# A two-block transformer kernel: the context's lane moves from the gate and up stage into the attention stage, with an order for each engine

**Profiler page.** One profiled execution on the slowest core, in us unless ns is written; L12 is line 12 of the kernel. 1 busy time (PEld: TensorE's weight loads), 2 busy tenths in 40 slices (PEclk: granted clock), 3 DMA queues, 4 the chain that ended last, 5 costly groups with the idle time before them and its releaser, 6 DMA issues.

```text
span 1351.0 us, 13067 instructions
## 1 busy us (share of the span) xinstructions
PE 1004.6 (74%) x5454; PEld 582.0 (43%) x5454; DVE 523.5 (39%) x995; ACT 292.5 (22%) x467; POOL 29.0 (2%) x38
## 2 busy tenths in 40 slices
PE   0796888899989999899997766555465555566585
PEld 0585667777666787687873211111111111111131
DVE  6876577687544498578663100000000000000001
ACT  2322344452242333562341100000000000000000
POOL 0001000000000000100110000000000000000000
PEclk9797798899989999899997867788867778766888
DMA  9796221567634469233269999999999999999996
GB/s 387 319 382 246 96 76 63 193 257 277 249 122 158 156 232 357 94 125 125 94 270 431 427 430 430 432 429 430 431 432 429 432 427 433 430 431 431 428 432 270
DMA packets 41147, 415.16 MB, mean 307 GB/s; under 512 B 4928, under 2 KB 4928, under 8 KB 7808
## 3 DMA queue, kind: packets, MB, share of 16 engines
q1 hardware_dynamic: 38304, 405.75, 73.2%
q10 hardware_dynamic: 2784, 8.57, 1.8%
HBM read 413.26 MB, written 1.05 MB: 307 GB/s over the span
## 4 chain that ended last, share of the span: by engine, by line
PE 43%; DMA 42%; DVE 10%; ACT 3%; issue 1%; POOL 0%; DVEq 0%; SPq 0%
DMA ring<-in_w_egu 25%; DMA ring<-in_w_ed 13%; PE PS L658 8%; PE PS L660 8%; PE PS L659 8%; PE PS L959 4%; PE PS L1275 3%; DMA arena<-in_w_ed 2%; PE PS L567 2%; DVE ringR L1496 2%; DMA ring<-in_w_in 1%; PE PS L1337 1%; DVE arena L1368 1%; ACT ringR L2403 1%; DVE ring L1410 1%
## 5 line engine op out<-in xcount | busy, mean ns | idle before, releaser
L1275 PE MATMUL PS<-ring,arena 128*32 128x512 f32 (+1 forms) x1152 | 173.1, 736 | 108.5 <-DMA ring<-in_w_egu 108.4
L658 PE MATMUL PS<-ringR,arenaR 128*128 128x512 f32 (+1 forms) x520 | 213.5, 411 | 21.5 <-DVE arenaR L1479 19.9
L660 PE MATMUL PS<-ringR,arenaR 128*128 128x512 f32 (+1 forms) x520 | 206.8, 398 | 0.0
L659 PE MATMUL PS<-ringR,arenaR 128*128 128x512 f32 (+1 forms) x520 | 206.6, 397 | 0.0
L1496 DVE TENSOR_TENSOR ringR<-ring,ringR 128x2048 fp32r<-128x2048 f32 (+1 forms) x66 | 148.7, 2254 | 98.1 <-ACT ringR L2403 98.0
L1368 DVE SCALAR_TENSOR_TENSOR arena<-arena,PS 128x256 f32<-128x256 f32 (+2 forms) x68 | 33.2, 497 | 370.5 <-ACT arena L2840 363.3
L2403 ACT ACTIVATE ringR<-ring 128x2048 fp32r<-128x2048 f32 (+1 forms) x66 | 123.9, 1885 | 89.2 <-PE PS L660 56.7
L1275 PEld LDWEIGHTS PS<-ring,arena 128*32 128x32 f32 x1152 | 36.3, 129 | 236.1 <-DMA ring<-in_w_egu 174.9
L1337 PE MATMUL PS<-ring,arena 128*32 128x512 f32 x512 | 88.3, 826 | 55.5 <-DMA ring<-in_w_ed 54.9
L658 PEld LDWEIGHTS PS<-ringR,arenaR 128*128 128x128 f32 x520 | 99.1, 191 | 48.1 <-DVE arenaR L1479 20.5
L2840 ACT ACTIVATE arena<-PS 128x512 f32<-128x512 f32 (+1 forms) x12 | 6.7, 561 | 502.6 <-PE PS L1275 502.6
(11 more groups left out here) (343 smaller groups left out, 878.1 us busy)
## 6 DMA issues: line engine op xcount, KB each, us to landing
ring<-in_w_egu SPq DMA_DIRECT2D x48, 2048.0 KB, 35.7
ring<-in_w_ed SPq DMA_DIRECT2D x32, 2048.0 KB, 33.8
ring<-in_w_vad SPq DMA_DIRECT2D x40, 1024.0 KB, 6.9
ring<-in_w_egu SPq DMA_DIRECT2D x24, 1536.0 KB, 29.6
arena<-in_w_egu SPq DMA_DIRECT2D x16, 2048.0 KB, 35.5
ring<-in_w_in SPq DMA_DIRECT2D x22, 1024.0 KB, 4.9
ring<-in_w_gu SPq DMA_DIRECT2D x22, 1024.0 KB, 4.8
arena<-in_w_ed SPq DMA_DIRECT2D x11, 2048.0 KB, 32.4
```

What stands on the lines that cost most here:

```text
L658: mm(o, xh(k, t), hi[:, c], start=k == 0, stop=False)
L659: mm(o, xh(k, t), s.viewr[:, c], start=False, stop=False)
L660: i = mm(o, xl(k, t), hi[:, c], start=False, stop=k == nk - 1)
L1275: i = mm(PS[32 * ee:32 * ee + 32, b + a_, 0:fw], XEv[:, k, grp, 32 * ee:32 * ee + 32], wv[:, ee, a_, :], start=k == 0, stop=k == 7, tile_p ...
```

**Starting point.**

| | before |
|---|---|
| median of 3 runs, us | 1354.22 (1354.01 to 1354.99) |
| the profiled execution: span, us | 1351.0 |
| PE busy, us (share) | 1004.6 (74%) |
| DVE busy, us (share) | 523.5 (39%) |
| ACT busy, us (share) | 292.5 (22%) |
| DMA, mean GB/s | 307 |
| chain that ended last | PE 43%, DMA 42%, DVE 10%, ACT 3% |

**Reference program.**

```python
def first_block(x, c, ...):
    mod = (silu(c) @ w_ada + b_ada)                       # six rows: shift, scale, gate, twice
    h = _rms_norm(x, g_pre_mix) * (1 + sc_m) + sh_m
    y = _hybrid_mixer(h, ...)                             # sparse + latent attention, out projection
    x = x + ga_m * _rms_norm(y, g_post_mix)
    h = _rms_norm(x, g_pre_ffn) * (1 + sc_f) + sh_f
    x = x + ga_f * _rms_norm(_swiglu(h, w_gate_up, w_down), g_post_ffn)

def second_block(x, c, ctx, c_ctx, ...):
    hc = _rmsnorm(ctx, norm1_w) * (1 + mod_c[1]) + mod_c[0]
    ctx_states = _context_states(hc, ...)                 # needs ctx and c_ctx alone, nothing of x
    h = _rmsnorm(x, norm1_w) * (1 + mod[:, 1]) + mod[:, 0]
    x = x + mod[:, 2] * _token_mixer(h, ..., ctx_states)
    h2 = _rmsnorm(x, norm2_w) * (1 + mod[:, 4]) + mod[:, 3]
    x = x + mod[:, 5] * _expert_choice_ffn(h2, ...)
    return _rmsnorm(x, final_norm_w)

def _context_states(hc, ...):
    gk, gv, gz, rk, rv = columns of hc @ w_in             # 256, 512, 32, 512, 512 columns
    log_a = log_sigmoid(gz @ gate_w + gate_b) / 16
    states = gk^T v under the decays of log_a, rk^T rv under fixed decays, both directions
```

**Patch.** The context's lane "x" runs among the lanes of the attention stage; three of the eight ring slots hold its buffers until its last product. Each engine of that stage has an order of its own, and the loads have one too. The lane's products come two at a step. The gate and up stage keeps the lanes "g" and "f". Beside this, gate rows are made by transposes of a broadcast column, and the product z with its 32 columns runs in four strips of the array, in the context and in the second block's in projection.

```diff
-ATT, FFN = schedules()
+CTX_PLACES = (5, 6, 7)
+ATT_LOADS = ("a24 a25 w0 a26 w1 a27 a28 a29 a30 a31 x0 x1 x2 x3 x4 x5 x6 v18 v19 o0 o1 o2 o3").split()
+ATT_PE = ("p p f f p i c 1 f 0 i i f c f c d d f 1 d f 1 f c f d 1 f d 0 i i 0 f d 0 f 1 i i c 1 f d f 1 f 0 i i i i i i f c 0 i i x x 0 1 x x c 1 x x x x 1 x x x x x x x x 0 x i i 0 x 0 i i 1 c c c x 0 x 1 x 0 x 1 0 c x x x x x x x x 0 x 1 x 1 x x x 0 1 0 x x 1 x 0 c c 1 0 x c x o o o o o o o").split()
+ATT_DVE = ("p p p f f c d f f x 1 c d f f c d f f x 0 1 1 i i i i d c 1 f f d 0 0 c f f d 0 d 1 1 i i f f 1 i i i f f x x 0 0 c x 0 x c 1 1 c i i i x i i 1 i i x x 0 0 x 0 c x c i i x i i i x x 1 1 0 0 x x 0 1 c i i c i x 1 1 o 0 0 1 0 o x x c 1 1 0 0 x c x o o o o o").split()
+ATT_ACT = ("...").split()
...
+FFN = weave({"g": 0, "f": 0}, {"g": 23, "f": 2 * len(UNITS_FFN)}, {}, "gf", "gf")
...
-        hc, CX, pc, GZc, rl_, ul, stc, GAc = al(2048), al(2048), al(2048), al(256), al(8), al(8), al(4), al(16)
+        hc, CX, pc = (ring[:, SLOT * n:SLOT * n + SLOT] for n in CTX_PLACES)
...
+            if n == first_ctx:
+                before_ctx = [holder[x] for x in CTX_PLACES]
+                for x in CTX_PLACES:
+                    holder[x] = ("context", None)
...
+                free = range(KEPT) if n >= first_in2 else [x for x in range(NROT) if x not in CTX_PLACES or not first_ctx <= n < last_ctx]
...
             def gate_rows(q, bank):
                 for c in range(8):
-                    i = mm(PS[:, bank + c // 4, ...], gcol[:, 8 * q + c:8 * q + c + 1].broadcast_to([128, 128]), ident, start=True, stop=True)
+                    i = tr(PS[:, bank + c // 4, ...], gcol[:, 8 * q + c:8 * q + c + 1].broadcast_to([128, 128]))
...
+            def context():                        # in tensor(e); before, the same products stood in the gate and up stage
+                for k in range(0, 8, 2):
...
+                        for t in range(2):
+                            i = tr(PS[:, bk, ...], two(pc)[:, t, 128 * j:128 * j + 128])
+                    yield
+                def proj(n):
...
+                    for k in range(k0, k0 + kk):
+                        for t in range(2):
...
+                            i = mm(PS[:, 6 + t, 0:wc], hcv[:, k, 128 * t:128 * t + 128], s.view[:, (k - k0) * wc:(k - k0 + 1) * wc], start=k == 0, stop=k == 7)
...
+                        if k % 2 or kk == 4:
+                            yield
...
+                for k in range(8):
+                    j = k % 4
+                    i = mm(PS[32 * j:32 * j + 32, 6, 0:256], GZW[:, k, :], hcv[:, k, :], start=k < 4, stop=k >= 4, tile_position=(0, 32 * j))
...
-            lanes = {"p": prepare(), "f": adas(24, 32), "0": attention(0), "1": attention(1), "i": indexer(), "d": prepare_d(), "c": compress(), "o": out1()}
-            for k in ATT:
+            lanes = {"p": prepare(), "f": adas(24, 32), "0": attention(0), "1": attention(1), "i": indexer(), "d": prepare_d(), "c": compress(), "o": out1(), "x": context()}
+            for k in ATT_PE:
                 next(lanes[k])
...
-            lanes = {"g": ffn(), "c": context()}
-            for k in FFN:
-                if k in lanes:
-                    next(lanes[k])
+            for _ in ffn():
+                pass
...
                     if n == 0:                    # in projection of the second block
                         for k in range(8):
-                            i = mm(PS[0:32, 6, 0:256], GZW[:, k, :], hT2[:, 256 * k:256 * k + 256], start=k == 0, stop=k == 7)
+                            j = k % 4
+                            i = mm(PS[32 * j:32 * j + 32, 6, 0:256], GZW[:, k, :], hT2[:, 256 * k:256 * k + 256], start=k < 4, stop=k >= 4, tile_position=(0, 32 * j))
...
-            lanes = {"g": ffn(), "c": context(), "f": vads(UNITS_FFN)}      # on DVE
+            lanes = {"g": ffn(), "f": vads(UNITS_FFN)}
```

More of the change, by code:

```diff
@@ L61, in weave @@
     return out
[L64 to L82, removed]
-UNITS_IN1, UNITS_OUT1, UNITS_FFN, UNITS_DN = list(range(8, 18)), [18, 19], [20, 21, 22, 23] + list(range(32, 38)), list(range(38, 48))
-ATT, FFN = schedules()
+UNITS_IN1, UNITS_OUT1, UNITS_FFN, UNITS_DN = list(range(8, 18)), [18, 19], [20, 21, 22, 23] + list(range(32, 38)), list(range(38, 48))
+CTX_PLACES = (5, 6, 7)
+ATT_LOADS = ("a24 a25 w0 a26 w1 a27 a28 a29 a30 a31 x0 x1 x2 x3 x4 x5 x6 v18 v19 o0 o1 o2 o3").split()
+ATT_PE = ("p p f f p i c 1 f 0 i i f c f c d d f 1 d f 1 f c f d 1 f d 0 i i 0 f d 0 f 1 i i c 1 f d f 1 f 0 i i i i i i f c 0 i i x x 0 1 x x c 1 x x x x 1 x x x x x x x x 0 x i i 0 x 0 i i 1 c c c x 0 x 1 x 0 x 1 0 c x x x x x x x x 0 x 1 x 1 x x x 0 1 0 x x 1 x 0 c c 1 0 x c x o o o o o o o").split()
+ATT_DVE = ("p p p f f c d f f x 1 c d f f c d f f x 0 1 1 i i i i d c 1 f f d 0 0 c f f d 0 d 1 1 i i f f 1 i i i f f x x 0 0 c x 0 x c 1 1 c i i i x i i 1 i i x x 0 0 x 0 c x c i i x i i i x x 1 1 0 0 x x 0 1 c i i c i x 1 1 o 0 0 1 0 o x x c 1 1 0 0 x c x o o o o o").split()
+ATT_ACT = ("p p f p i x f f x c c f f 1 d d x 1 x f f 0 i i f f c c 0 i i 1 1 f f 1 f f 0 0 d d d d d i i x f f 0 i i i i i i 1 1 x 1 x 0 0 c c c x i i 1 1 x 0 i i x 0 0 1 x i i 0 x x 0 0 1 1 c c c c x 0 1 o o 1 1 0 0 1 0 x x x o o").split()
+FFN = weave({"g": 0, "f": 0}, {"g": 23, "f": 2 * len(UNITS_FFN)}, {}, "gf", "gf")
 MIX_PE = ("w g w g w g w g g w g g w r g w g w w g g r w g r w g r w g g r w r g g g r w r r r").split()
@@ L314, in build @@
         b2v, mx_c, sm_c = al(64), al(8), al(8)
-        wi, mx8, IS, MSK1 = al(16), al(8), al(256), al(256)
+        IS, MSK1, wi, mx8 = mods2[:, 0:256], mods2[:, 256:512], mods2[:, 512:528], mods2[:, 528:536]
         MSK = [prv[:, 0, 768:896], MSK1]
-        smalls = [al(12) for _ in range(2)]
+        smalls = [mods2[:, 536:548], mods2[:, 548:560]]
+        GZc, rl_, ul, stc, GAc = mods2[:, 560:816], mods2[:, 816:824], mods2[:, 824:832], mods2[:, 832:836], mods2[:, 836:852]
+        hc, CX, pc = (ring[:, SLOT * n:SLOT * n + SLOT] for n in CTX_PLACES)
+        assert top[0] <= ARENA - 1536
         OA, OB = prv[:, :, 0:512], prv[:, :, 1304:1816]
@@ L439, in build @@
             want_vad(n)
-        seen = {"f": 0, "c": 0, "u": 0, "g": 0}
-        for k in ATT:
[L442 to L452, removed]
+        first_ctx = len(ORDER)
+        for k in ATT_LOADS:
+            i = int(k[1:])
+            if k[0] == "a":
+                want_ada(i)
+            elif k[0] == "w":
+                want("w1c", i, D["w1c"][i], 2048)
+            elif k[0] == "v":
+                want_vad(i)
+            elif k[0] == "o":
+                want_dense("out1", i)
+            else:
+                n = PLAN_CTX[i][2] * G_CTX[PLAN_CTX[i][0]][1]
+                want("ctx", i, D["w_ctx"][i][:, 0:n], n)
+        last_ctx = len(ORDER) + 2
+        seen = {"f": 0, "g": 0}
         for k in FFN:
@@ L455, in build @@
                 want_dense("gu", seen["g"])
[L456 to L460, removed]
             if k == "f" and seen["f"] % 2 == 0:
@@ L504, in build @@
             if n < first_moe:
-                s = min(range(NROT if n < first_in2 else KEPT), key=lambda x: -1 if holder[x] is None else turn[holder[x]])
+                free = range(KEPT) if n >= first_in2 else [x for x in range(NROT) if x not in CTX_PLACES or not first_ctx <= n < last_ctx]
+                s = min(free, key=lambda x: turn.get(holder[x], -1))
             else:
@@ L534, in used @@
                 return at("pe ret ot", 1)
+            if name == "context":
+                return at("pe ctx sr", 3)
             if name == "ada":
@@ L545, in used, with ctx_place @@
             return at(f"pe {name} slot", i)
+        def ctx_place(n):
+            return used(*before_ctx[n])
         def out_ready(S, g, t):
@@ L868, in compress @@
                     yield
+            def context():
+                for k in range(0, 8, 2):
+                    bk = 6 + k // 2 % 2
+                    w.wait_ge(*at("v nc x0"))
+                    w.wait_ge(*at("a nc x1"))
+                    if k == 0:
+                        w.wait_ge(*at("v d vu"))
+                        w.wait_ge(*at("a d vu"))
+                    elif k == 2:
+                        w.wait_ge(*at("v ada out", 31))
+                    else:
+                        w.wait_ge(*(at("a nc h", 0) if k == 4 else at("v nc h", 2)))
+                    for j in (k, k + 1):
+                        for t in range(2):
+                            i = tr(PS[:, bk, 256 * (j % 2) + 128 * t:256 * (j % 2) + 128 * t + 128], two(pc)[:, t, 128 * j:128 * j + 128])
+                    i.then_inc(*sig("pe nc tr", k))
+                    yield
+                def proj(n):
+                    g, k0, kk = PLAN_CTX[n]
+                    wc = G_CTX[g][1]
+                    s = slot("ctx", n)
+                    w.wait_ge(*s.ready)
+                    if n == 0:
+                        w.wait_ge(*at("a nc h", 4))
+                        w.wait_ge(*at("v nc h", 6))
```

(245 more changed lines are left out.)

143 lines of the change are left out of this document (7 added, 136 removed).

**Estimate beforehand.** The prediction took gate and up as bound by PE, everything up to the experts as one chain, and the experts as bound by their loads. Its terms, -87 + 42 - 5 = -50 us, gave 1304 us, range 1284 to 1328 us.

**After the run.** The kernel now needs 2.7% less time.

| | before | after |
|---|---|---|
| median, us (4 runs each) | 1354.12 (1353.37 to 1354.99) | 1318.12 (1313.82 to 1320.11) |
| the profiled execution: span, us (own time of after: 1313.82 us) | 1351.0 | 1312.0 |
| PE busy, us | 1004.6 | 981.3 |
| DVE busy, us | 523.5 | 522.9 |

The changed kernel takes 36.0 us less: the ratio is 0.9729, with a 95% interval of 0.9710 to 0.9747. Its profiled execution is the fastest of its four, so the two traces stand 39.0 us apart.

A forecast was written before the change was run, and what follows sets the result against it.

The forecast's parts named there:

- Gate and up, -87 us: Gate and up stage: moving the context's lane out saves 69 us of PE matmuls and 20 us of waits, about 87 us.
- 18 to 20 us of waits: Gate and up: waits brought by the context's norm and log sigmoid on DVE and ACT, 20 us counted as gone.
- Attention, +42 us: Attention stage: taking in the lane's 67 us, it grows by 30 us packed without gaps, about 42 us with a third unfilled.
- 37 us of PE's idle time and lower clock: Attention stage: PE busy 119.5 of 140 us, about 103 us at full clock, leaving some 37 us to fill.
- Gate rows and z, -5 us: Transposed gate rows and z in strips: together save about 5 us in all.
- The strongest way to slower, 1358 us: Attention: lane steps waiting for DVE or ACT hold attention, ring slots delay loads; stage 95 us longer; slower given 0.04.

**Why the prediction came out, and where it was off.**

The prediction was 1304 us, a range of 1284 to 1328 us and a chance of 0.93 for faster; the measured 1318.1 us lies in the range, and the time fell by 36.0 us where 50 were forecast. Its sum was -87 us in gate and up, +42 us in attention, -5 us for gate rows and z.

The main cause is that the context's work is cheaper beside attention than beside gate and up, since PE has room there: in the attention stage of the kernel before it was idle for 28.3 of 157.7 us, at a granted clock of 0.86. In gate and up PE had next to no such room (busy 208.8 of 220.1 us at a clock of 0.97, and most of the idle time was the lane's own waits); with the lane left out there the kernel took 1280.3 us instead of 1355.5, so it cost 75.2 us. In attention, with the lane left out of the changed kernel, it took 1285.9 us instead of 1318.1, so there it costs about 32 us. The difference is 43 us. The rest of the change (the orders, the buffers in the ring, gate rows and z) gives 5.6 us of it back: without the lane in either, the changed kernel is slower by that much. That leaves 37.4 us; 1.4 us of them are the kernel before, which took 1355.5 us beside these runs and 1354.1 us beside the changed kernel.

**Gate and up, -87 us: the mis-sized step.** The lane's matmuls came to 69 us as the prediction said. It added 18 to 20 us of waits, out of the 34 us that the stretch from 271 to 497 us leaves beside 528 dense matmuls and the lane. But the gate row at 497 us stands behind four slots of the down stage: 96 of down's own matmuls, 22 us at 0.233 us each, are in these 34 us, and 12 us are left for waits. PE's waits in the trace say 10.7 us (6.3 for the log sigmoid's result on DVE, 2.6 and 1.5 for the norm, 0.3), and 69 + 10.7 = 79.7 us is what was lost up to the transposes that close gate and up. Down's gate row adds 0.9 us, so the traces show 80.7 us for gate, up and down with rounding: 6 us short of the forecast.

**Attention, +42 us: the sum came out, in part by luck.** The prediction set the lane's 67 us against 37 us of PE's idle time and lower clock in a 140 us window, of which two thirds, some 25 us, would be filled. The traces show 42.4 us. Taking PE's idle time and (1 - clock) x length from the stage, this is some 62 us more of work at full clock, 12 us less idle time and 8 us less lost to the clock: by this rough account both terms were about 5 us smaller than forecast, and that they offset each other is luck. The new orders, which the prediction put at nothing, make the stage 17.3 us longer in the traces without the lane (175.8 against 158.5), and the whole time by the 5.6 us above.

That the lane is paid for with PE's idle time and lower clock, as the prediction had it, was tested. Leaving the lane out of the changed kernel brought back 17 us of idle time, and the clock of the stage fell from 0.93 to 0.78. Putting the lane behind attention cost 54.7 us, to 1372.9 us, slower than the kernel before. And with constants multiplied in its place, without any wait for DVE or ACT, 34 us of matmuls cost 3 us (1288.8 us in all against 1285.9 with none), and 69 us of them cost 37 us (1323.3 us), 5 us more than the lane. So the first 34 us were nearly free, and the next 34 us were paid in full: the room is limited. Most of it need not be idle time: the same orders without the lane lose some 39 us to the clock by the account, beside 33 us of idle time.

The Trainium skill's page "TensorE: Matmul & The Clock Gate" (section "What's actually happening") says that the throttled clock is the default state and that the array's activity releases it. By that rule, work put into a thin stage speeds up its neighbours; the trace agrees, with a clock of 0.74 over 60 us of attention without the lane and 1.00 with one filler matmul a step (a single 128x512 product of constants at each of the lane's 40 steps). Earlier in the stage it does not show: from 130 to 140 us of the changed kernel PE is busy for 10.00 of 10 us at a clock of 0.50, and why stays open.

**Gate rows and z, -5 us: of which the traces show less outside attention.** Alone, z fell from 3.57 to 1.00 us and a gate row from 1.79 to 0.87 us. In the down stage 0.9 us arrived, in the second block's in projection and mixer 0.7 us; the parts in attention are already in its 42.4 us. With both put back as they were, the kernel took 1325.4 us, 7 us more than the changed one, but its runs spread over 9 us; 3 and 7 us are not told apart, and this size stays open.

**The strongest way to slower, 1358 us**, did not come: it asked for attention to grow by 95 us through waits of the lane in the fixed orders. The stage grew by 42.4 us, and PE is idle for 16.3 us of it, less than the 28.3 us before. With the lane set behind attention the stage did grow by 104 us, to a time of 1372.9 us, but another way: the lane held nothing behind it in attention, it filled no idle time there, and its own chain added 18 us of waits.

So of the 14 us between forecast and measured time, 6 are gate, up and down (80.7 for 87 us), 4 are gate rows and z (0.7 us for 5, as down's gate row is counted with down), and 3 stand between the traces' -39.0 us and the medians' -36.0 us, since the profiled execution was the fastest of its four. Why the four spread over 6 us (granted clocks of 0.860 to 0.887 over the whole run) was not tried.

**What to carry to other kernels.**

Price a piece of work by the stage in which it runs: what PE pays in full beside dense products may be half free beside small matmuls with waits, where it fills idle time and raises the clock for the rest; without it, a stage can be thinner and yet no shorter. Read waits from the waits themselves, not from the length of a stage less its products, and mark a stage's ends by events that belong to it. An order that is laid out for a lane isn't good by itself: the same order with the lane left out was 17 us worse in attention than the old one in the traces, 5.6 us in the whole time, and the same lane behind attention cost 55 us more than among it.

**What the runs showed of the hardware that was not expected.**

34 us of extra matmuls of 128x512 on PE, spread over attention in 40 steps, cost 3 us of 1286 (the stage's trace: 1.0 us less, but beside the slowest of the four executions without them), while the granted clock of the stage went from 0.78 to 0.89 and idle time from 33.4 to 15.2 us. Before the lane's products begin the clock still stands low, 0.50 from 130 to 140 us in the changed kernel, as without the lane and with one filler matmul a step. PE is busy all that time, with the compression's matmuls (line 836) and other small ones:

```profile
120.00:130.00 10.00, 8.53 (x58) 6.05 (x58) 4.44 (x22) 8.33 (x21) 0.22 (x1) 0.76 0.88 331
130.00:140.00 10.00, 10.00 (x52) 8.08 (x53) 6.39 (x28) 3.67 (x12) 0.71 (x1) 0.50 0.02 7
...
150.00:160.00 10.00, 9.61 (x76) 7.77 (x74) 3.59 (x15) 4.29 (x13) 0.00 (x0) 1.00 0.45 164
```

These are windows of the changed kernel; 0.50 is the lower of the clock's two levels, 1.2 GHz. So a busy PE can still run at the low clock; why it does so here was not tried. Eight products of 32 output columns in four strips took 1.00 us instead of 3.57, 3.6 times less. The Trainium skill's page "TensorE: Matmul & The Clock Gate" (section "Why this matters for your kernels") says that outputs at partitions 32j land in column groups of their own, and gives 2.38 times for three such tiles; the trace agrees that they overlap, here with four.
